# Gathers released by TensorE's block count, and a diagonal written ten sums later

### What does this kernel compute?

```python
def block(args):
    xb, idb, gb = args                       # tokens, picked expert numbers, gates
    ub = jnp.take(u_tab, idb, axis=0)        # u_tab, v_tab: 16384 x 2048
    act = jax.nn.gelu(jnp.einsum('tkd,td->tk', ub, xb).astype(jnp.float32))
    vb = jnp.take(v_tab, idb, axis=0)
    return jnp.einsum('tk,tkd->td', (gb * act).astype(xb.dtype), vb)
```

### Which lines change?

A gather behind the 36th (counted from 0) also waits until TensorE has done a number of blocks that grows evenly with the gather's number: first up-blocks behind the 48th, then down-blocks, up to the 116th down-block for the last gather. `U_TAKES` follows that pace (69 takes instead of 66 before the rest). The diagonal is written behind sum 182 instead of 172, and the places of two scalings and one subtraction shift.

```diff
-U_TAKES = (0, 0, 0, 1, 1, 4) + (7, 7, 7, 7, 7, 6, 6, 5, 4, 4)
+U_TAKES = (0, 0, 0, 1, 1, 6) + (7, 6, 6, 6, 7, 6, 6, 7, 6, 4)
+PACED = S0_TAKES + 4
+LAST_AT = 116
 V_TAKES = N_TAKES - S0_TAKES - sum(U_TAKES)
-DIAG_TAKE = 172
-SUM_TAKES = (176, 182)
-LOWER_TAKE = 186
+DIAG_TAKE = 182
+SUM_TAKES = (176, 179)
+LOWER_TAKE = 188
...
+        def blocks_ahead(g):
+
+            return (g - PACED) * (NB - HELD + LAST_AT) // (N_TAKES - 1 - PACED)
...
                 elif g >= S0_TAKES:
                     pool.wait_ge(s_p0, HELD // BATCH)
+                if g > PACED:
+                    n = blocks_ahead(g)
+                    if n <= NB - HELD:
+                        pool.wait_ge(s_wmm, N_U + HELD + n)
+                    else:
+                        pool.wait_ge(s_vmm, n - (NB - HELD))
                 pool.indirect_dma_start(out=gat[slot][:], out_offset=None, in_=utab if kind == "u" else vtab,
```

### Where does the old version spend its time?

How to read it: one execution, slowest core, us unless ns; L and a number is a source line. 1 busy time by engine, 2 the same in 40 slices (tenths; PEclk the granted TensorE clock), 3 DMA queues, 4 the chain that set the end, 5 groups by cost and what they waited for, 6 DMA issues and landing times.

```text
span 1821.8 us, 26623 instructions
## 1 busy us (share of the span) xinstructions
PE 1739.8 (96%) x11476; PEld 1646.3 (90%) x11476; DVE 1070.0 (59%) x1396; ACT 265.7 (15%) x491; POOL 226.5 (12%) x210
## 2 busy tenths in 40 slices
PE   8999999998999999999999999999999999999997
PEld 5888888877999999999988889999888888899997
DVE  6667778698699959973554545234454445400554
ACT  3003311443632111220000000000000000000002
POOL 0000000000000012212222213221111111100220
PEclk9999999999999999999999999999999999999999
DMA  9999889876767699999999999999999999998991
GB/s 389 421 421 418 362 276 421 367 298 260 278 255 248 249 295 421 416 353 357 423 421 421 423 421 423 398 395 418 421 421 421 421 420 421 421 394 325 356 421 64
DMA packets 95341, 671.93 MB, mean 369 GB/s; under 512 B 12576, under 2 KB 12992, under 8 KB 14768
## 3 DMA queue, kind: packets, MB, share of 16 engines
q1 hardware_dynamic: 53376, 383.24, 52.7%
q0 software_dynamic: 29008, 208.49, 28.1%
q10 hardware_dynamic: 12864, 78.85, 11.2%
HBM read 664.36 MB, written 6.18 MB: 368 GB/s over the span
## 4 chain that ended last, share of the span: by engine, by line
PE 61%; DMA 35%; DVE 3%; ACT 1%; SPq 0%; issue 0%; ACTq 0%; DVEq 0%
PE ps L529 32%; DMA vmore<-vtab 17%; PE ps L812 16%; DMA wraw<-wst 10%; DMA mod_first<-wmod 6%; PE ps L789 2%; PE ps L518 1%; PE ps L519 1%; PE ps L520 1%; DMA gat<-utab,gidx 1%; PE ps L668 1%; PE ps L669 1%; PE ps L670 1%; DVE mod_first L1235 1%; DVE wlo L1395 0%; PE ps L537 0%
## 5 line engine op out<-in xcount | busy, mean ns | idle before, releaser
L529 PE MATMUL ps<-h,wraw 128*128 128x160 f32 (+1 forms) x4160 | 589.8, 301 | 21.1 <-ACT act_u L1083 9.9
L529 PEld LDWEIGHTS ps<-h,wraw 128*128 128x128 f32 x4160 | 571.7, 190 | 33.1 <-ACT act_u L1083 13.9
L1566 DVE SCALAR_TENSOR_TENSOR yacc<-gat,pact,yacc 128x2048 f32<-128x2048 f32 x96 | 225.6, 2350 | 196.0 <-DMA gat<-vtab,gidx 194.7
L1555 DVE SCALAR_TENSOR_TENSOR gat<-gat,hrep 128x2048 f32<-128x2048 f32 x96 | 219.8, 2290 | 194.7 <-DMA gat<-utab,gidx 194.7
L812 PE MATMUL ps<-p,wraw 128*128 128x160 f32 x2048 | 288.6, 301 | 13.3 <-DMA wraw<-vtab 13.3
L812 PE MATMUL ps<-p,vmore 128*128 128x160 f32 x2048 | 288.5, 301 | 13.4 <-DMA vmore<-vtab 13.4
L812 PEld LDWEIGHTS ps<-p,wraw 128*128 128x128 f32 x2048 | 279.5, 190 | 21.5 <-DMA wraw<-vtab 21.5
L812 PEld LDWEIGHTS ps<-p,vmore 128*128 128x128 f32 x2048 | 279.5, 190 | 21.3 <-DMA vmore<-vtab 21.3
L529 PE MATMUL ps<-hid,wraw 128*128 128x256 f32 x832 | 180.7, 379 | 0.0
L529 PEld LDWEIGHTS ps<-hid,wraw 128*128 128x128 f32 x832 | 157.7, 190 | 21.2
L1673 POOL DMA_INDIRECT gat<-vtab,gidx x96 | 112.5, 1172 | 491.3 <-DVE yacc L1566 456.0
(11 more groups left out here) (267 smaller groups left out, 1295.7 us busy)
## 6 DMA issues: line engine op xcount, KB each, us to landing
wraw<-wst SPq DMA_DIRECT2D x131, 1024.0 KB, 10.9
wraw<-wst ACTq DMA_DIRECT2D x71, 1024.0 KB, 8.9
mod_ring<-wmod SPq DMA_DIRECT2D x67, 1024.0 KB, 11.3
wraw<-vtab SPq DMA_DIRECT2D x64, 1024.0 KB, 33.1
vmore<-vtab SPq DMA_DIRECT2D x64, 1024.0 KB, 33.2
mod_first<-wmod SPq DMA_DIRECT2D x22, 1024.0 KB, 20.0
g_ring<-wmod SPq DMA_DIRECT2D x7, 1024.0 KB, 7.1
x<-xT SPq DMA_DIRECT2D x4, 512.0 KB, 5.4
```

The source lines that it names most:

```text
L529: r = mm(ps_w[k % 2][:, 0:T - low], wraw[:, j, kk, :], src[:, kk, low:T], start=(kk == 0), stop=(kk == KD - 1))
L1555: V.scalar_tensor_tensor(gat[slot][:], gat[slot][:], 1.0, hrep[:, s_], ALU.mult, ALU.mult, accum_out=dots[:, s_, k:k + 1]).then_inc(s_used, 1)
L1566: V.scalar_tensor_tensor(yacc[:, s_], gat[slot][:], pact[:, s_, k:k + 1], yacc[:, s_], ALU.mult, ALU.add).then_inc(s_used, 1)
```

### What were the times without the change?

| | before |
|---|---|
| median of 3 runs | 1826.87 us (1824.24 to 1827.06) |
| the profiled execution's own time | 1823.57 us |
| its span in the trace | 1821.8 us |
| PE busy | 1739.8 us (96%) |
| DVE busy | 1070.0 us (59%) |
| DMA moved | 671.93 MB, mean 369 GB/s |
| chain that ended last | PE 61%, DMA 35%, DVE 3%, ACT 1% |

### Did it help?

New time over old: 0.9896, so faster.

The kernel with the change took 1808.01 us (median of 4 runs, 1805.16 to 1810.93) against 1825.84 us before (a fourth run of the kernel before, beside it, is counted in). The ratio is 0.9896, 95% interval 0.9879 to 0.9913: 1.0% or some 18 us faster, where 41 us were forecast. The profiled execution took 1805.16 us with a span of 1803.4 us.

What follows compares the result with a forecast made beforehand. Behind the 48th up-block DMA at 421 GB/s bounds TensorE, still slightly after the change. Block excess 21 us plus closing rows 10 us make 31 us lost instead of 72, 41 us less: 1786 us, range 1770 to 1806 us.

Steps and rivals of the forecast that it cites:

- 41 us were forecast: Whole kernel: TensorE loses about 31 us instead of 72 behind the 48th up-block, giving 1786 us.
- 4.35 us a block: TensorE's undisturbed time for one block of 32 instructions, 183.91 / 1352 x 32.
- 72 us before and 31 us after: Behind the 48th up-block: 13% of 553 us in two contended stretches lost before; 21 us plus 10 us after.
- 0.11 us a block: Paced blocks: 4.46 us at 421 GB/s over 4.35 us undisturbed, 21 us over 196 blocks.
- 10 us for the closing rows: Paced stretch: about 4 MB of rows for the end load there too, costing 10 us more.
- TensorE is held by full DMA engines: Contended stretches behind the 48th up-block: DMA full at 421 GB/s, 16 blocks take 80 us, 5.0 us each.
- a paced block takes 4.46 us: Behind the 48th up-block: a block and its gather share are 1.88 MB, 4.46 us at 421 GB/s.
- 155 gathers, 0.79 a block, and 196 blocks: 48th up-block to 116th down-block: gathers spread over 80 up-blocks and 116 down-blocks, instead of 1.0 a block.
- there is no stop before the diagonal any more: VectorE at sum 172: its 101.61 us wait goes, since the 182nd gather is released only behind the 103rd down-block.
- twelve blocks are enough for the last sums: End of kernel: the last gather leaves twelve blocks, 52 us, enough for its landing and closing sums; the tail stays.
- The strongest way to a slower kernel: Last up-batch and end: gathers land late, down-block 4 and final row sums wait, about 1840 us; chance of slower 0.04.

### Why the gain was half of what was forecast

The measured gain comes from the pace. With the paced gathers and their takes alone, and the diagonal where it was, the kernel took 1803.14 us, ratio 0.9885 (0.9863 to 0.9908); with the later diagonal alone it took 1828.07 us, ratio 1.0017 (1.0007 to 1.0026); with both 1808.01 us, 0.9896 (0.9879 to 0.9913). In the kernel before, gathers ran at one a block while the DMA engines were full, and each pushed a block aside; later they stood still while TensorE ran free. Spread out, 99 gathers beside 113.0 blocks became 96 beside 120.5 in the 540 us from 1060 us on.

The forecast set the time that TensorE loses to loads, over its 4.35 us a block, at 72 us before and 31 us after. By stretches, as length less blocks x 4.35 us:

| stretch, us | lost before | forecast after | lost after |
|---|---|---|---|
| 840 to 1060 | 21.9 | 5 | 22.8 |
| 1060 to 1600 | 48.4 | 13 | 15.8 |
| 1600 to 1760 | 0.7 | 13 | 13.1 |
| sum | 71.0 | 31 | 51.7 |

(The forecast's column spreads its 0.11 us a block over the 45, 120 and 30 blocks of each stretch and puts the 10 us for the closing rows in the last.)

- That TensorE is held by full DMA engines, and by how much before: right, 71.0 us for 72. The DMA engines moved 420 to 422 GB/s in the held stretches of both kernels. In the kernel before, two queues with work shared them about alike: from 1360 to 1440 us 16 gathers went out beside 511 / 32 = 16 blocks. The Trainium skill, page "DMA: Bandwidth & Descriptors", section "Queues, rings and completion order", says that each DMA engine takes turns between the queue rows that have work, a packet at a time; the trace agrees, with those 16 beside 16.
- That a paced block takes 4.46 us: right where the pace binds. From 1060 to 1600 us a block took 540 / 120.5 = 4.48 us.
- That 155 gathers, 0.79 a block, and 196 blocks are all that the DMA engines have to move from the 48th up-block to the 116th down-block, at 421 GB/s throughout: this step failed. With the closing rows the forecast had 372 MB and 884 us for it; the kernel took 906 us, from 821 to 1727 us, and moved 378 MB at a mean of 417 GB/s. The sum took the first 37 gathers, which do not wait for the count, as issued by the 48th up-block. At 821 us 32 were, so that 160 were left instead of 155: 5 x 2.49 = 12 us. And from 820 to 840 us the DMA engines moved 233 GB/s instead of 421, 3.8 MB less: 9 us. Together that is 21 of the 22 us, worked out from the trace; no kernel ran without these two. Why the DMA engines were slower in those 20 us stays open; the copies of token rows for the next gathers (1 MB, not in the sum) fall into them.
- Where it shows: from 840 to 1060 us 22.8 us were lost instead of 5, 18 of the 21 us by which the table misses. GpSimd stood for 26 us behind the 34th gather, until 853.80 us. TensorE had then done six more blocks, and by the rule 42 gathers could have been out. From there 29 gathers went out as fast as VectorE emptied buffers, as before the change: 42 gathers beside 45.3 blocks, 0.93 a block, and 220 / 45.3 = 4.85 us a block.
- The arrears counted as bytes, wherever they were put. With a pace that begins eight blocks later and so binds at once, TensorE did 2.8 blocks more from 860 to 1040 us, lost 3.3 afterwards, and the kernel took 1806.30 us. With the sixth up-batch ahead of two of VectorE's takes, so that the 26 us wait became 3.6 us, it took 1804.86 us. Neither differs from the change by more than the intervals. Both too had 32 gathers out at the 48th up-block and moved only 248 and 256 GB/s from 820 to 840 us, and from there to the 116th down-block both took 906 to 907 us.
- That there is no stop before the diagonal any more, as a part of the gain: the stop went (101.61 us to no wait), but it was worth nothing. The later diagonal alone filled the DMA engines from 1660 us on (421 instead of 243 GB/s) and left them idle from 1740 us on, and TensorE did its 297 instructions in 40 us either way. With the pace alone a stop of 38.53 us stayed, and the time was not longer.
- That the closing rows cost 10 us: about right. From 1600 to 1760 us 13.1 us were lost, for 13 in the forecast. With 3 MB of them loaded 26 blocks later, the longest wait for a load in that stretch moved with them, and the kernel took 1803.15 us, which can't be told from the change.
- That twelve blocks are enough for the last sums: right. VectorE had all closing sums written by 1751.75 us, before TensorE's last four blocks; with the last gather at down-block 122 instead of 116 the kernel took 1802.34 us, not longer.
- The strongest way to a slower kernel, late gathers that hold the fourth down-block and the final sums (about 1840 us), did not occur.

### What carries over to other kernels?

Spreading optional transfers evenly beside streamed ones paid here where they came out of stretches in which they held the engine that sets the time; filling idle DMA time behind the last held block paid nothing. Before an even rate is put into a sum, count what is in arrears when the rate starts, and read the DMA rate of the stretch in which it starts: here five gathers were owed, 2.49 us each at 421 GB/s, and moving gathers about within the full stretch gave no time back. Test the two halves of such a change apart, since the more visible wait (101 us on VectorE) was the one that cost nothing.

### What did the runs show of the hardware?

When the 4 MB of closing rows joined gathers and blocks, TensorE waited 4.97 us for a load, and the block behind the wait took 6.69 us, 2.08 us more than the one ahead of it. Instructions of the kernel after in order of time (start us, us):

```profile
1611.26 4.61 PE L818 MATMUL ps<-p,vmore 128*128 128x160 f32 x32 [1.27 <-DMA vmore<-vtab]
...
1620.84 6.69 PE L818 MATMUL ps<-p,vmore 128*128 128x160 f32 x32 [4.97 <-DMA vmore<-vtab]
```

The granted clock of that stretch, by the windows of the same kernel, is below full speed in both lines, with 0.87 in the 20 us in which the wait ended:

```profile
1600.00:1620.00 20.00, 14.60 (x106) 14.12 (x104) 6.13 (x3) 0.00 (x0) 2.81 (x3) 0.96 1.01 422
1620.00:1640.00 20.00, 17.78 (x111) 17.30 (x112) 5.93 (x4) 0.00 (x0) 4.74 (x2) 0.87 1.01 421
```

The Trainium skill, page "TensorE: Matmul & The Clock Gate", section "Part 1: The HAM clock gate (the "warmup" mystery)", says that the clock has two levels, 1.2 and 2.4 GHz, and that an idle array falls to the lower one. The trace agrees as far as a mean can show it, 0.87 in the 20 us with the end of the 4.97 us wait. With 3 MB of the rows loaded 26 blocks later the clock was 1.00 from 1600 to 1640 us, and 0.83 from 1720 to 1740 us, where the wait of 3.98 us stood. From 1060 to 1600 us of the kernel after, where no wait for a load was longer than 0.6 us, the granted clock was 1.00.
